# A hybrid decoder layer on eight cores: an 18-slot weight ring, one convolution buffer, squares in the low part's place, whole first transfers, a dense warm-up and a prefix freed tile by tile

## The chip, the cores and the metric

The kernel runs as one program on the 8 NeuronCores of one Trainium2 chip. The sequence of 512 positions is shared out: each core makes the 64 output rows of its own block, and whatever it needs of the positions before it computes again for itself; the cores exchange nothing. The metric is the device time of the slowest core in microseconds (us), as a median over several executions.

## The reference

```
proj = x @ w_in   # x: 512 x 2048, w_in: 2048 x 10752
q, k, v, g_attn, x_rnn, g_rnn, m_attn, m_rnn = split(proj)   # 1024,256,256,1024,2048 x4
attn = sliding_window_attention(q, k, v, sinks, rel_bias)    # window 128, 16 heads, 4 kv heads
y_attn = (attn * silu(g_attn)) @ w_attn_out
h = rg_lru(causal_depthwise_conv(x_rnn, conv_w, conv_b), w_r, b_r, w_i, b_i, lru_lambda)
y_rnn = (h * silu(g_rnn)) @ w_rnn_out
mixed = sigmoid(m_attn) * y_attn + sigmoid(m_rnn) * y_rnn
out = layer_norm(alpha * x + mixed @ w_out, ln_g, ln_b)
```

In `rg_lru`, r and i are sigmoids of block-diagonal products (16 blocks of 128 channels), log a = -8 r softplus(-lambda), a = exp(log a), the input is sqrt(1 - a^2) (i x), and h is the scan h[s] = a[s] h[s-1] + input[s] over the positions. All inputs are float32.

## The kernel before

**The work of a core.** The recurrent path needs every position up to the core's block, so `x_rnn` is computed for all 512 positions (a prefix), in float32r with each operand split into a high part (a rounded copy) and a low part (what the rounding left); a product is three matmuls: high x high, high x low, low x high. `xt` holds the split prefix, 16 k tiles of 128 rows by 512 positions. The other projections are needed for the core's own 64 rows only and are plain float32 matmuls in which the weights are streamed past `x_own`, `attn_t`, `h_own` or `mixed_t`: `own_unit` takes one weight unit (128 x 1024, 512 KB) as two matmuls, one per half of the output columns, into the two halves of the partitions. 208 such units are read, with 32 units of `w_x` (`wx`), 8 of `w_k` and `w_v` together (`kv`) and 8 of x. All of them pass once through a ring `raw` of 16 slots of 512 KB (`RING`), in the order `STREAM`; a table made at build time gives each one its slot and whom it must wait for (`SLOT`, `BEFORE_IT`, `free_after`, `slot_free`). SyncE (SP) issues them one behind the other and waits before each until its slot is free. Late in the program the place of `xt` becomes 16 further slots, `raw_more`: eight after the first and eight after the second half of the last channel tile's product.

**The stages (`STEPS`).** Stage A: while the eight x units arrive, their splits (ScalarE high, VectorE low) feed the products of channel tiles t = 0 and 1; its weights are the first units of `wx`, split into `wx_hi`, `wx_lo` for t = 0 and into `kv_hi`, `kv_lo` for t = 1 (`split_of`). Stage K: keys and values, one kv unit per step, each split by `kv_high` and `kv_low`; behind it own units of q. `kv_high(1)` writes the place from which t = 1 took its second half of weights, and so waits for the end of stage A. `softplus_end`, 15 small operations of VectorE and the scales behind them, stands after `kv_low(4)` and before `kv_low(5)`. Then a round for each channel tile c = 2 to 15, with four steps: half a product, a batch of 5 or 6 own units, the other half, another batch. Beside it runs the recurrence of tile c - 1: gates at step 0 (`recurrent_gates`, six matmuls), `gate_sigmoids` and `decays` at step 1, `norm_square` at step 2, `norm_root` and `recurrence` (with the scan) at step 3; at step 3 also the convolution of tile c (`convolution_begin`, `convolution_taps`) and its split. `rec` and `drive` have two buffers (`NR = 2`), as has the convolved `xc`.

**The tail.** `BEFORE` names the own units that are spread over the rounds (`SHARES`), `HELD` and `TAIL` those that are kept for the end. The last two tiles' recurrences are done only in the tail, and the units of `w_rnn_out` ("rn") for k = 14 and 15 must wait for them; TensorE does gates, the residual and held rn units in the meantime. Then the two branches are merged and turned, and 32 units of `w_out` ("out") follow, the last of them out of the ring; then the layer norm.

**The start.** x unit 0 and the two first wx units are fetched in six pieces: 512 columns of x (256 KB), 256 columns each of two wx units (128 KB, rows of 1 KB), and then the rest. TensorE runs 7 warm-up matmuls of 64 x 64 zeros by 256 columns (`WARM_UP`).

**Waits by bank.** Own units of the groups in `GROUPS` take the two halves of `own_bank` in turn (`bank_turn`); a group's first unit waits until the group two before it has been read. Group ("at", 1) so waits for the sigmoid of group ("ma", 1), which ScalarE does at step 1 of round 10 behind the two gate sigmoids.

## Time and profile before

| | us |
|---|---|
| median of 3 runs | 448.41 (447.3 to 475.05) |
| the profiled execution | 448.3 |
| its span, the slowest core (core 1) | 446.5 |
| spans of the eight cores | 443.7 to 446.5 |
| TensorE busy in the span | 429.2 |
| VectorE, ScalarE busy | 195.1, 210.9 |
| moved by DMA | 139.73 MB |

The span runs from the first to the last instruction of the slowest core; around it lie 1.8 us of the profiled execution's time. Busy time of TensorE counts matmuls from their start to their modelled end, so full slices mean that it waited for nothing, not that it ran at its peak. Everything below is of core 1 where no core is named.

### The profile page before, as it was taken

How to read it: one execution, taken by the hardware profiler on the slowest of the kernel's cores; microseconds unless marked ns; L12 is line 12 of the kernel's file. 1: busy time of each engine (PE TensorE's matmuls, PEld its weight loads, DVE VectorE, ACT ScalarE, POOL GpSimd, SP SyncE). 2: the span in 40 equal slices, each digit the busy share in tenths (PEclk: the TensorE clock that was granted, in tenths of full speed). 3: DMA queues.
4: the chain of work that ended last, by engine and by line, in shares of the span. 5: the costliest groups of instructions: out<-in, count | busy, mean ns of one | idle time of the engine just before them, and what ended most of it. 6: DMA issues, size and time to landing. Idle time of an engine off the chain costs nothing.

```text
span 446.5 us, 5029 instructions; the slowest of 8 cores (443.7 to 446.5 us)
## 1 busy us (share of the span) xinstructions
PE 429.2 (96%) x1920; PEld 241.3 (54%) x1920; DVE 195.1 (44%) x300; ACT 210.9 (47%) x277; POOL 7.2 (2%) x17
## 2 busy tenths in 40 slices
PE   8899999999999999999999999999999999998983
PEld 4674546565555555565656555655555555643321
DVE  3656644546726351534444342625252525443003
ACT  4534159644655554635364544455455555671000
POOL 0000030000000001000000000000000000000000
PEclk9999999999999999999999999999999999999997
DMA  7999999999999999999999999999999999999991
GB/s 225 314 322 342 326 294 307 330 345 335 318 320 348 336 310 300 342 327 343 338 305 322 325 328 295 309 306 321 313 316 304 310 331 317 338 344 327 326 305 54
DMA packets 41043, 139.73 MB, mean 313 GB/s; under 512 B 4683, under 2 KB 7276, under 8 KB 41020
## 3 DMA queue, kind: packets, MB, share of 16 engines
q1 hardware_dynamic: 40220, 137.27, 94.6%
q0 software_dynamic: 800, 2.15, 1.9%
q8 instruction: 15, 0.25, 0.3%
q14 instruction: 8, 0.07, 0.0%
HBM read 138.56 MB, written 0.84 MB: 312 GB/s over the span
## 4 chain that ended last, share of the span: by engine, by line
PE 80%; DMA 12%; DVE 3%; ACT 2%; SPq 2%; issue 1%; DVEq 0%
PE own_bank L940 30%; PE xr_bank L903 13%; PE xr_bank L904 11%; PE xr_bank L905 11%; PE misc L940 5%; DMA raw<-kv_units 4%; DMA raw<-own_units 4%; DMA raw<-x_units 3%; PE gate_bank L951 2%; PE gate_bank L953 2%; PE gate_bank L952 2%; SPq L371 1%; PE own_bank L921 1%; PE misc L980 1%; DVE kv_lo L609 1%
## 5 line engine op out<-in xcount | busy, mean ns | idle before, releaser
L940 PE MATMUL own_bank<-raw,x_own 128*64 128x512 f32 x512 | 115.4, 596 | 0.0
L903 PE MATMUL xr_bank<-xt,wx_hi 128*128 128x512 f32 x240 | 97.6, 407 | 2.3 <-DVE xt L604 2.3
L904 PE MATMUL xr_bank<-xt,wx_hi 128*128 128x512 f32 x240 | 94.2, 392 | 0.0
L905 PE MATMUL xr_bank<-xt,wx_lo 128*128 128x512 f32 x240 | 93.8, 391 | 0.0
L940 PEld LDWEIGHTS own_bank<-raw,x_own 128*64 128x64 f32 x512 | 34.8, 137 | 67.0 <-issue 66.6
L903 PEld LDWEIGHTS xr_bank<-xt,wx_hi 128*128 128x128 f32 x240 | 45.2, 188 | 33.6 <-issue 21.3
L622 DVE SCALAR_TENSOR_TENSOR xc<-xr_bank,lasting_sb,xc 128x511 f32<-128x511 f32 (+2 forms) x48 | 35.9, 748 | 46.2 <-ACT xc L444 45.0
L614 DVE TENSOR_TENSOR wx_lo<-raw,wx_hi 128x1024 fp32r<-128x1024 f32 x29 | 35.4, 1222 | 46.0 <-ACT wx_hi L436 45.9
L905 PEld LDWEIGHTS xr_bank<-xt,wx_lo 128*128 128x128 f32 x240 | 45.2, 188 | 10.0
L904 PEld LDWEIGHTS xr_bank<-xt,wx_hi 128*128 128x128 f32 x240 | 45.3, 189 | 8.5
L463 ACT ACTIVATE rec<-gate_bank,lasting_sb 128x512 f32<-128x512 f32 x16 | 11.0, 688 | 81.2 <-PE gate_bank L953 81.2
L636 DVE TENSOR_TENSOR drive<-drive,xc 128x512 f32<-128x512 f32 x16 | 11.1, 693 | 72.3 <-ACT drive L464 72.3
L444 ACT ACTIVATE xc<-xr_bank,lasting_sb 128x512 f32<-128x512 f32 x16 | 12.4, 774 | 61.9 <-PE xr_bank L905 61.9
L436 ACT ACTIVATE wx_hi<-raw 128x1024 fp32r<-128x1024 f32 x29 | 30.2, 1043 | 1.8 <-DMA raw<-wx_units 1.8
L940 PE MATMUL misc<-raw,h_own 128*64 128x512 f32 x128 | 28.9, 596 | 1.8 <-DVE h_own L660 1.8
L463 ACT ACT_TABLE_LOAD x16 | 20.5, 1283 | 0.3
L472 ACT ACT_TABLE_LOAD x16 | 20.5, 1283 | 0.3
L480 ACT ACT_TABLE_LOAD x16 | 20.5, 1283 | 0.3
L653 DVE TENSOR_TENSOR_SCAN norm<-rec,drive 128x512 f32<-128x512 f32 x16 | 19.6, 1225 | 1.7
L940 PEld LDWEIGHTS misc<-raw,h_own 128*64 128x64 f32 x128 | 8.7, 137 | 18.8 <-issue 16.1
L428 ACT ACTIVATE kv_hi<-raw 128x1024 fp32r<-128x1024 f32 x8 | 8.4, 1055 | 19.0 <-DMA raw<-kv_units 13.9
L940 PE MATMUL own_bank<-raw,mixed_t 128*64 128x512 f32 x64 | 15.0, 598 | 2.2 <-DMA raw<-own_units 2.0
(148 smaller groups left out, 411.3 us busy)
## 6 DMA issues: line engine op xcount, KB each, us to landing
raw<-own_units SPq DMA_DIRECT2D x192, 512.0 KB, 13.1
raw<-wx_units SPq DMA_DIRECT2D x30, 512.0 KB, 12.6
raw_more<-own_units SPq DMA_DIRECT2D x16, 512.0 KB, 15.0
raw<-kv_units SPq DMA_DIRECT2D x8, 512.0 KB, 17.7
raw<-x_units SPq DMA_DIRECT2D x7, 512.0 KB, 13.8
gate_raw<-gate_units SPq DMA_DIRECT2D x16, 128.0 KB, 15.4
ln_gb<-ln POOLq DMA_DIRECT2D x4, 256.0 KB, 10.4
raw<-wx_units SPq DMA_DIRECT2D x2, 384.0 KB, 6.9
```

What stands on the lines that cost most here:

```text
L436: A(split_of(t)[0][:, h, :], raw_of(("wx", t, h)), ACT.Copy).then_inc(wx_hi_ready, 1)
L444: A(xc[:, t % 2, :], xr_bank[:, t % 2, :], ACT.Identity, scale=chan_sb[:, t, 3:4], bias=chan_sb[:, t, 4:5]).then_inc(conv_begun, 1)
L463: A(rec[:, t % NR, :], gate_bank[:, 0, :], ACT.Sigmoid, bias=chan_sb[:, t, 5:6]).then_inc(sig_r_ready, 1)
L472: A(decay_sq[:, :], rec[:, t % NR, :], ACT.Exp, scale=scales[:, 2, t:t + 1]).then_inc(decay_sq_ready, 1)
L480: A(norm[:, :], norm[:, :], ACT.Sqrt).then_inc(norm_ready, 1)
L614: V.tensor_tensor(lo[:, h, :], raw_of(("wx", t, h)), hi[:, h, :], ALU.subtract).then_inc(wx_lo_ready, 1)
L622: V.scalar_tensor_tensor(xc[:, t % 2, back:S], xr_bank[:, t % 2, 0:S - back], chan_sb[:, t, 3 - back:4 - back], xc[:, t % 2, back:S], ALU. ...
L653: V.tensor_tensor_scan(norm[:, :], rec[:, t % NR, :], drive[:, t % NR, :], 0.0, ALU.mult, ALU.add).then_inc(scan_done, 1)
L903: mm(bank, hi, xt[:, k, 0, :], start=(k == 0), stop=False)
L904: mm(bank, hi, xt[:, k, 1, :], start=False, stop=False)
L905: return mm(bank, lo, xt[:, k, 0, :], start=False, stop=(k == KT - 1))
L940: ins = mm(bank[rows], tokens[:, k, :], weights[:, CHUNK * n:CHUNK * n + CHUNK], start=(k == 0 and kind != "out"), stop=(k == last))
```

## The change

- The ring gets 18 slots. To make place, `rec` and `drive` get one buffer instead of two (`NR = 1`), `xc` one (tile 0 borrows `sig_ma`), and `decay_sq` shares its place with `xc_lo`.
- a^2 is no longer an Exp of ScalarE but a product of VectorE (`norm_square`), one per channel tile.
- `gates_done` counts after three of the six gate matmuls and again after six; the first sigmoid waits for three.
- The start: x tile 0 with its weights for both t comes as one unit "first" 0, x tile 1 with its weights as "first" 1, the weights of k tiles 4 to 7 as "first" 2; each is one transfer of 512 KB with rows of 4 KB. VectorE makes the high part of t = 0, ScalarE the rest; `recurrence_first` waits part by part.
- The warm-up is 5 matmuls of 128 x 128 ones by 256 columns.
- kv unit 1 is split in two pieces of 512 columns, and `previous_keys` waits for each.
- Each k tile of `xt` is given back as soon as the last product has used it (`prefix_used`).
- Of rn, 6 units of the second half instead of 8 are spread over the rounds; the two others go into tail step 1. The batches shift with it: in round 10 step 1, two units of group ("at", 0) instead of one now precede the first of ("at", 1).
- The constants with halves are made on the core, so that `lasting` shrinks from 260 to 132 KB.

```diff
-RING = 16
+RING = 18
-BEFORE += [(("rn", p), k) for p in range(2) for k in range(HK)]
-HELD = [(("rn", p), k) for p in range(2) for k in range(HK, KT - 2)]
+BEFORE += [(("rn", p), k) for p in range(2) for k in range(HK - 2 * p)]
+HELD = [(("rn", p), k) for p in range(2) for k in range(HK - 2 * p, KT - 2)]
...
-free += [(DONE["rec", KT - 1, k // HK], RING + k, ("rec", KT - 1, k // HK)) for k in range(KT)]
+free += [(DONE["rec", KT - 1, k // HK] - (HK - 1 - k % HK) / HK, RING + k, ("prefix", k, 0)) for k in range(KT)]
...
-        NR = 2
+        NR = 1
...
-        xc = sb("xc", [P, 2, S])
+        xc = sb("xc", [P, S])
         xc_hi = sb("xc_hi", [P, S], F32R)
-        xc_lo = sb("xc_lo", [P, S], F32R)
+        low_place = ExitStack()
+        xc_lo = sb("xc_lo", [P, S], F32R, where=low_place)
+        low_place.close()
+        decay_sq = sb("decay_sq", [P, S])
...
-        WARM_UP = 7
+        WARM_UP = 5
...
             def gate_sigmoids(t):
-                act.wait_ge(gates_done, t + 1)
+                act.wait_ge(gates_done, 2 * t + 1)
                 if t >= NR:
                     act.wait_ge(scan_done, t - NR + 1)
                 A(rec[:, t % NR, :], gate_bank[:, 0, :], ACT.Sigmoid, bias=chan_sb[:, t, 5:6]).then_inc(sig_r_ready, 1)
+                act.wait_ge(gates_done, 2 * t + 2)
                 A(drive[:, t % NR, :], gate_bank[:, 1, :], ACT.Sigmoid, bias=chan_sb[:, t, 6:7]).then_inc(sig_i_ready, 1)
...
-                A(decay_sq[:, :], rec[:, t % NR, :], ACT.Exp, scale=scales[:, 2, t:t + 1]).then_inc(decay_sq_ready, 1)
...
             def norm_square(t):
+                dve.wait_ge(decay_ready, t + 1)
+                dve.wait_ge(gates_done, 2 * t + 2)
+                dve.wait_ge(gated_x, t + 1)
+                V.tensor_tensor(decay_sq_of(t), rec[:, t % NR, :], rec[:, t % NR, :], ALU.mult).then_inc(decay_sq_ready, 1)
+                dve.wait_ge(tanh_ready, t + 1)
                 dve.wait_ge(decay_sq_ready, t + 1)
-                dve.wait_ge(tanh_ready, t + 1)
...
+            def first_high(u):
+                item = ("first", u, 0)
+                act.wait_ge(landed_sem(item), landed_count(item))
+                if u < 2:
+                    A(xt[:, u, 0, :], raw_of(item)[:, 0:S], ACT.Copy).then_inc(x_hi_ready, 1)
+                for t in (1,) if u < 2 else (0, 1):
+                    hi, lo, whole = first_weights(u, t)
+                    A(hi, whole, ACT.Copy).then_inc(wx_hi_ready, 1)
...
+                if u < 2:
+                    dve.wait_ge(landed_sem(item), landed_count(item))
+                    V.tensor_copy(hi, whole).then_inc(first_hi_ready, 1)
...
-            V.memset(warm, 0.0).then_inc(zeros_ready, 1)
+            V.memset(warm, 1.0).then_inc(warm_ready, 1)
...
-                mm(gate_bank[0:OWN, 0, 0:SPAN], warm[0:OWN, 0:OWN], warm[0:OWN, 0:SPAN], start=True, stop=True)
+                mm(gate_bank[:, 0, 0:SPAN], warm[:, 0:P], warm, start=True, stop=True)
...
-                A(kv_hi[:, u % 2, :], raw_of(("kv", u, 0)), ACT.Copy).then_inc(kv_hi_ready, 1)
+                for cols in kv_pieces(u):
+                    A(kv_hi[:, u % 2, cols], raw_of(("kv", u, 0))[:, cols], ACT.Copy).then_inc(kv_hi_ready, 1)
```

How the instructions move. First SyncE's queue at the start, before; the name left of the arrow is the tile written, the other the tensor read:

```order
L358 DMA raw<-x_units 128x512
L361 DMA raw<-wx_units 128x256 x2
L358 DMA raw<-x_units 128x512
L361 DMA raw<-wx_units 128x768 x2
L371 DMA raw<-x_units 128x1024 x3
L371 DMA raw<-wx_units 128x1024 x2
L371 DMA raw<-x_units 128x1024 x2
L366 DMA lasting_sb<-lasting 128x520
```

and the same place in the changed kernel:

```order
L403 DMA raw<-first_units 128x1024 x2
L403 DMA raw<-x_units 128x1024
L403 DMA raw<-first_units 128x1024
L403 DMA raw<-x_units 128x1024 x2
L403 DMA raw<-wx_units 128x1024 x2
L403 DMA raw<-x_units 128x1024 x2
L398 DMA lasting_sb<-lasting 128x264
```

Six pieces of 1.5 MB together became three whole units, the third of them behind x unit 1; x unit 4, behind the second pair of wx, is the ninth unit of the stream in both.

TensorE's tail before, from the last gates on (`misc<-raw,h_own` are rn units, two matmuls each; `mixed_t` stands for out units; `own_bank<-lasting_sb` is the residual):

```order
L953 MATMUL gate_bank<-xc_hi,gate_lo 128x512
L930 MATMUL own_bank<-lasting_sb,x_own 64x128 x16
L940 MATMUL misc<-raw,h_own 64x512 x18
L958 MATMUL gate_bank<-lasting_sb,mixed 128x128 x4
L940 MATMUL misc<-raw,h_own 64x512 x2
```

and in the changed kernel:

```order
L1031 MATMUL gate_bank<-xc_hi,gate_lo 128x512
L1008 MATMUL own_bank<-lasting_sb,x_own 64x128 x16
L1018 MATMUL misc<-raw,h_own 64x512 x22
L1035 MATMUL gate_bank<-lasting_sb,mixed 128x128 x4
L1018 MATMUL misc<-raw_more,h_own 64x512 x2
```

Two more rn units, four matmuls, stand behind the last gates.

ScalarE's last recurrence before, from its first sigmoid to the root (`rec`, `drive` take the sigmoids, `norm` Tanh and root):

```order
L463 ACTIVATE rec<-gate_bank,lasting_sb 128x512
L464 ACTIVATE drive<-gate_bank,lasting_sb 128x512
L472 ACT_TABLE_LOAD
L472 ACTIVATE decay_sq<-rec,scales 128x512
L475 ACTIVATE norm<-rec,scales 128x512
L476 ACTIVATE rec<-rec,scales 128x512
L480 ACT_TABLE_LOAD
L480 ACTIVATE norm<-norm 128x512
```

and in the changed kernel:

```order
L497 ACTIVATE rec<-gate_bank,lasting_sb 128x512
L499 ACTIVATE drive<-gate_bank,lasting_sb 128x512
L507 ACTIVATE norm<-rec,scales 128x512
L508 ACT_TABLE_LOAD
L508 ACTIVATE rec<-rec,scales 128x512
L512 ACT_TABLE_LOAD
L512 ACTIVATE norm<-norm 128x512
```

One ACTIVATE less; the number of table loads is the same, and the first of the two now stands behind the Tanh.

## Rows read from the trace of the kernel before

**Rows 1.** the page, part 3: packets, MB, share of 16 engines' time.

```profile
q1 hardware_dynamic: 40220, 137.27, 94.6%
```

**Rows 2.** windows of 20 us: length, busy by engine, granted clock, DMA share, GB/s.

```profile
60.00:80.00 20.00, 20.00 (x89) 11.29 (x88) 7.70 (x11) 15.28 (x19) 2.16 (x5) 1.00 1.03 301
380.00:400.00 20.00, 20.00 (x115) 11.59 (x115) 8.85 (x15) 15.17 (x19) 0.00 (x0) 1.00 1.00 339
```

**Rows 3.** what TensorE waited for: us in total, times, longest.

```profile
PE xr_bank L903 <- DVE xt L604: 2.3, 3, 1.3
PE own_bank L940 <- DMA raw<-own_units: 2.0, 4, 1.4
PE misc L940 <- DVE h_own L660: 1.8, 1, 1.8
PE misc L912 <- DVE kv_lo L609: 1.1, 1, 1.1
PE own_bank L940 <- ACT sig_ma L494: 0.8, 1, 0.8
```

**Rows 4.** timeline, the start: start us, us, engine, line, instruction.

```profile
1.99 6.23 PE L1007 MATMUL gate_bank<-g_rnn_t 64*64 64x256 f32 x14 [1.99 <-DVE g_rnn_t L765]
...
8.15 0.79 PE L903 MATMUL xr_bank<-xt,wx_hi 128*128 128x512 f32 x1
...
10.02 0.63 PE L904 MATMUL xr_bank<-xt,kv_hi 128*128 128x512 f32 x1
10.45 0.63 PE L905 MATMUL xr_bank<-xt,kv_lo 128*128 128x512 f32 x1
...
11.40 0.40 PE L905 MATMUL xr_bank<-xt,wx_lo 128*128 128x512 f32 x1
11.64 0.39 PE L903 MATMUL xr_bank<-xt,kv_hi 128*128 128x512 f32 x1
```

**Rows 5.** windows at the start, columns as in rows 2.

```profile
0.00:6.00 6.00, 4.01 (x10) 2.22 (x11) 1.71 (x3) 1.91 (x2) 0.20 (x4) 1.00 0.48 79
7.00:8.00 1.00, 1.00 (x3) 0.23 (x1) 0.55 (x2) 0.78 (x2) 0.00 (x0) 1.00 1.03 412
```

**Rows 6.** timeline of ScalarE: the first split on core 0.

```profile
6.02 0.63 ACT L410 ACTIVATE xt<-raw 128x512 fp32r<-128x512 f32 x1 [4.01 <-DMA raw<-x_units]
```

**Rows 7.** timeline of TensorE: the last stall of the prefix stage.

```profile
23.52 0.50 PE L903 MATMUL xr_bank<-xt,wx_hi 128*128 128x512 f32 x1 [0.15 <-DVE xt L604]
```

**Rows 8.** timeline of VectorE: the low parts of kv units 1, 4 and 5.

```profile
35.90 1.23 DVE L609 TENSOR_TENSOR kv_lo<-raw,kv_hi 128x1024 fp32r<-128x1024 f32 x1 [4.97 <-ACT kv_hi L428]
48.21 1.23 DVE L609 TENSOR_TENSOR kv_lo<-raw,kv_hi 128x1024 fp32r<-128x1024 f32 x1 [2.47 <-ACT kv_hi L428]
53.17 1.22 DVE L609 TENSOR_TENSOR kv_lo<-raw,kv_hi 128x1024 fp32r<-128x1024 f32 x1
```

**Rows 9.** transfers issued in 40:60, then 280:300; last, median us to landing.

```profile
raw<-own_units SPq DMA_DIRECT2D x10, 512.0 KB, 22.3
...
raw<-own_units SPq DMA_DIRECT2D x11, 512.0 KB, 7.7
```

**Rows 10.** timeline of ScalarE and TensorE in the tail.

```profile
394.20 0.69 ACT L463 ACTIVATE rec<-gate_bank,lasting_sb 128x512 f32<-128x512 f32 x1 [1.81 <-PE gate_bank L953]
396.78 0.72 ACT L472 ACTIVATE decay_sq<-rec,scales 128x512 f32<-128x512 f32 x1
...
395.89 5.32 PE L940 MATMUL misc<-raw,h_own 128*64 128x512 f32 x24
```

**Rows 11.** the chain that ended last, its last transfer.

```profile
418.37 19.32 DMA raw<-own_units
```

**Rows 12.** one round: the scan, and the next round's first sigmoid.

```profile
213.31 1.23 DVE L653 TENSOR_TENSOR_SCAN norm<-rec,drive 128x512 f32<-128x512 f32 x1
...
220.80 0.69 ACT L463 ACTIVATE rec<-gate_bank,lasting_sb 128x512 f32<-128x512 f32 x1 [6.74 <-PE gate_bank L953]
```

**Rows 13.** a VectorE product of 512 columns, from the groups by line.

```profile
L636 DVE TENSOR_TENSOR drive<-drive,xc 128x512 f32<-128x512 f32 x16 | 11.1, 693 | 72.3 <-ACT drive L464 72.3
```

More of the change, by code:

```diff
@@ L73 @@
     if c == "A":
-        STREAM.append(("x", j, 0))
-        if j in (0, XU // 2 - 1):
-            STREAM += [("wx", t, int(j > 0)) for t in range(2)]
+        STREAM += [("first", 0, 0), ("first", 1, 0)] if j == 0 else [("x", j, 0)]
+        if j == 1:
+            STREAM.append(("first", 2, 0))
+        if j == XU // 2 - 1:
+            STREAM += [("wx", t, 1) for t in range(2)]
         ITEMS.append(("first", j, 0))
@@ L132, in free_after @@
         return DONE["first", a, 0] - 0.5
+    if kind == "first":
+        return DONE["first", a // 2, 0] - 0.6
     if kind == "kv":
@@ L135, in free_after @@
     if kind == "wx" and a < 2:
[L136 removed]
+        return DONE["first", XU // 2 - 1, 0] - 0.4
     if kind == "wx":
@@ L242, in hybrid_layer @@
         g_attn = g_rnn[:, 0, :]
-        warm = g_rnn_t[:, :, :].rearrange("p k n -> p (k n)")
-        WARM_UP = 7
+        warm = sig_ma[:, 1, 0:SPAN]
+        WARM_UP = 5
         one_hot_sb = g_rnn[0:BUCKETS + 1, 1, 0:SPAN]
@@ L307, in landed_count, with xc_of, decay_sq_of @@
         def landed_count(item):
-            return 16 * (TURN[AT[item]] - (SLOT[AT[item]] in SLOT[:3]))
+            return 16 * TURN[AT[item]]
+        def xc_of(t):
+            return sig_ma[:, 1, :] if t == 0 else xc
+        def decay_sq_of(t):
+            return sig_ma[:, 1, :] if t == 0 else decay_sq[:, :]
         def bank_of(g):
@@ L318, in split_of, with first_weights, kv_pieces @@
             return (kv_hi, kv_lo) if t == 1 else (wx_hi, wx_lo)
+        def first_weights(u, t):
+            n = UK * P if u < 2 else 2 * UK * P
+            whole = raw_of(("first", u, 0))
+            whole = whole[:, S + n * t:S + n * t + n] if u < 2 else whole[:, n * t:n * t + n]
+            hi, lo = split_of(t)
+            return hi[:, 0, UK * P * u:UK * P * u + n], lo[:, 0, UK * P * u:UK * P * u + n], whole
+        def kv_pieces(u):
+            return [slice(0, CHUNK), slice(CHUNK, UNIT)] if u == 1 else [slice(0, UNIT)]
         def read_of(g):
@@ L340, in slot_free @@
                     sp_eng.wait_ge(items_done, DONE["keys", a, 0])
+                elif kind == "prefix":
+                    if a % HK < HK - 1:
+                        sp_eng.wait_ge(prefix_used, a - a // HK + 1)
+                    else:
+                        sp_eng.wait_ge(items_done, DONE["rec", KT - 1, a // HK])
                 else:
@@ L347, in _ @@
                     src = x_units[a]
+                elif kind == "first":
+                    src = first_units[a]
                 elif kind == "kv":
@@ L512, in _ @@
                     if j == 0:
-                        for piece in range(2):
-                            x_high_first(piece)
-                            wx_high_first(piece, 0)
-                            wx_high_first(piece, 1)
+                        first_high(0)
+                        first_high(1)
                     else:
                         x_high(j)
+                    if j == 1:
+                        first_high(2)
                     if j == XU // 2 - 1:
@@ L769, in _ @@
                     if j == 0:
-                        for piece in range(2):
-                            x_low_first(piece)
-                            wx_low_first(piece, 0)
-                            wx_low_first(piece, 1)
+                        first_low(0)
+                        first_low(1)
                     else:
                         x_low(j)
+                    if j == 1:
+                        first_low(2)
                     if j == XU // 2 - 1:
@@ L850, in _ @@
                 for g in GROUPS:
-                    if READ_AT.get(g) == step and g[0] == "q":
-                        dve.wait_ge(items_done, DONE["own", g, KT - 1])
-                        V.tensor_copy(q_tok, own_bank[:, bank_turn(g)[0], :]).then_inc(bank_read[bank_turn(g)[0]], 1)
-                    if READ_AT.get(g) == step and g[0] == "at":
+                    if READ_AT.get(g) == step:
                         attention_branch(g[1])
@@ L905, in recurrence_part, with recurrence_first @@
                 return mm(bank, lo, xt[:, k, 0, :], start=False, stop=(k == KT - 1))
+            def recurrence_first(t):
+                hi, lo = (part[:, 0, 0:P] for part in split_of(t))
+                bank = xr_bank[:, t % 2, :]
+                if t == 0:
+                    pe.wait_ge(first_hi_ready, 1)
+                    pe.wait_ge(x_hi_ready, 1)
+                else:
+                    pe.wait_ge(wx_hi_ready, 1)
+                mm(bank, hi, xt[:, 0, 0, :], start=True, stop=False)
+                pe.wait_ge(wx_lo_ready, t + 1)
+                mm(bank, lo, xt[:, 0, 0, :], start=False, stop=False)
+                if t == 0:
+                    pe.wait_ge(x_lo_ready, 1)
+                mm(bank, hi, xt[:, 0, 1, :], start=False, stop=False)
             def previous_keys(u):
```

170 lines of the change are left out of this document (92 added, 78 removed).

## Prediction

> **What bounds the kernel now.** I read the page first, then windows, then the waits of TensorE, and then the timelines around each wait. The page names two suspects at once: TensorE is busy 429.2 us of 446.5 (96%), and the queue of SyncE's transfers fills 94.6% of the DMA engines' time [rows 1]. The windows show the same: of the 17 windows of 20 us from 60 to 400 us, 16 have TensorE busy for 20.00 us of 20 (the other lacks the 0.8 of sig_ma below), and the DMA share in them is 1.03 to 0.97 [rows 2], the first and the last of them. Which of the two leads is told by two other views. TensorE waits for a transfer 2.0 us in all, 4 times, and all of it in the last 15 us [rows 3]. And the time from a transfer's issue to its landing falls from 22.3 us (issued at 40 to 60 us) to 7.7 us (280 to 300 us) [rows 9]: with one unit in 1.6 us (524 KB at 330 GB/s) some 14 of 16 slots are in flight early and only 5 later, so that some 11 hold landed data. The DMA is ahead there and is held back by slots, and TensorE leads. Early and in the tail it is the other way about. So only what lies on TensorE's line counts: the start, and the waits of [rows 3], 2.3 (xt) + 2.0 (transfers) + 1.8 (h_own) + 1.1 (kv_lo) + 0.8 (sig_ma) = 8.0 us.
>
> **The change part by part.**
>
> *Start.* Now the warm-up fills TensorE from 1.99 to 8.2 us, the first real matmul starts at 8.15, and from one start to the next it is 0.43 us (10.02 to 10.45), later 0.24 (11.40 to 11.64) [rows 4]; six intervals are long. The granted clock column says 1.00 throughout; the intervals say that this is 1.2 GHz and then 2.4 GHz, after 6.2 us of small warm-up matmuls that did not raise it and 2.7 us of dense ones. The new warm-up is shorter (5 matmuls at 0.87 us, the old ones' time each, are 4.3 us; a zeroing of 256 instead of 1024 columns starts it 0.6 us earlier), ends near 5.7 us, and is dense. So the first real matmul could start near 5.8 us at the full clock: 2.3 + 6 x 0.2 = 3.6 us earlier. But that isn't what the stage's end hangs on. The last stall of stage A, at 23.52 us, waits for the low part of x unit 4 [rows 7], the ninth unit, and behind it TensorE has 48 matmuls, 11 us, without a stall. The end of A moves only as far as that unit's landing moves. At the start the DMA delivers 79 GB/s on average in the first 6 us, 0.47 MB in all, against 412 GB/s from 7 to 8 us [rows 5]. This is when the first x piece and the pieces with rows of 1 KB are under way. With whole units at half of 412 GB/s from 1.7 us on, 0.9 MB would be there by 6 us, 0.42 MB more, which at 330 GB/s is 1.3 us; at all of 412 from 2.8 us on it would be 1.32 MB, 0.85 more, 2.5 us. So the term lies between 0 (the same slow start) and 2.5 us, and I take 1.3, the middle, since no row tells the ends apart.
>
> The Trainium skill, DMA: Bandwidth & Descriptors, Specifications, says that transfers reach line rate from 512 B on. By this rule the rows of 1 KB cost nothing and the start's term is 0; the trace's 79 GB/s in that window doesn't look like it, but it can't tell row length from a cold start.
>
> *kv unit 1.* Its high part waits for the end of A, its low part runs 35.90 to 37.13, and TensorE waits 1.1 us for it [rows 3, 8]. In two pieces and with a high part about as long as the low one's 1.23, the first piece is ready after half of the work of both engines, 1.2 us earlier; the wait becomes 0 to 0.2, gain 1.0. What is late next: `kv_low(4)` waits for its unit's landing (48.21), behind it stand 3.7 us of softplus work, and `kv_low(5)` follows at 53.17 and releases TensorE at 54.4 [rows 8]. On core 1 TensorE has nothing left to do by then, so that there the gain in K is what the landing of kv 4 gains: the start's 1.3 plus 0.4 (128 KB less of constants at 330 GB/s) plus 0.1 (one scale less). I count 0.5 for kv on core 1 and up to 1.0 on others.
>
> *sig_ma.* The 0.8 us [rows 3] go: two units instead of one stand before the group that waits (0.88 us, 5.32/6 [rows 10]), and the first gate sigmoid starts three matmuls (0.7 us) earlier. Gain 0.8.
>
> *h_own.* In the tail TensorE has 5.32 us of rn units [rows 10] and then waits 1.8 us [rows 3] for the last recurrence. Two more units are 1.77 us of work, taken from before the gates, so the chain starts that much earlier. The chain itself: first sigmoid 0.7 earlier, no decay_sq between (0.7) [rows 10]; but then a product of 0.69 [rows 13] stands ahead of the sum on VectorE, which the table load of 1.28 us ahead of the root covered; 1.42 us for both is 0.2 to 0.3 more than that. Net 1.0 earlier. Cover: 1.77 + 1.0 against the wait of 1.8, so 1.0 us of slack. Gain 1.8. The product in the other 15 rounds lies on VectorE, which is busy 44%; it costs nothing as long as the scan stays ahead, and ScalarE is relieved by 16 x 0.72.
>
> *Single buffers.* The first sigmoid now waits for the scan of the tile before. That scan ends at 214.54, the sigmoid starts at 220.80 [rows 12]: 6.3 us of slack, against 0.7 us more work on VectorE. Cost 0; if the slack were gone, 14 rounds would pay each microsecond.
>
> *Ring and prefix.* Between 60 and 360 us two more slots change nothing, TensorE leads. They let the DMA enter the tail two units further on: 3.2 us. The last transfer takes 19.32 us from issue [rows 11], the DMA is saturated from 380 us on [rows 2], and TensorE waits 2.0 us for the last units. TensorE's own gain before the tail is 1.3 + 0.5 + 0.8 = 2.6 us and 1.8 in it, with the waits 2.0 gone 6.4; the DMA's is 2.6 + 3.2 and a few tenths from the prefix tiles given back one by one, 6.1. So 1.7 of the 2.0 us go and 0.3 stay. Without the two slots nearly all of the other gains would have turned into waits for transfers here.
>
> *Sum.* 1.3 + 0.5 + 0.8 + 1.8 + 1.7 = 6.1 us. From the span of 446.5 that is 440.4, and with 1.8 us around it 442.2. The other cores (443.7 to 445.6) have smaller waits to lose and come out at 438 to 440; I round the slowest to 442.0. The profiled execution (448.3) is the median of the runs (448.41) within 0.1.
>
> **The rivals.**
>
> *A: the start is slow whatever the rows are.* On core 0 even the first piece, with rows of 2 KB and nothing before it, is split only at 6.02 us, after 4.01 us of waiting for it [rows 6]; that speaks for a cold start. Against it: the average of [rows 5] has the 1 KB pieces in it. Then the start's term is 0: 442.0 + 1.3 = 443.3. This is also what the skill's rule in the part on the start comes to.
>
> *B: the start pays in full.* If the DMA delivers at full rate from 3 us on, the ninth unit lands 2.5 us earlier and the clock is up: 1.2 more, and kv's full 1.0 on all cores, 0.5 more. With one unit less in the way at the end, some 0.9 more: 442.0 - 2.6 = 439.4.
>
> *C: the DMA is the bound of the whole.* Its share is near 1 all along [rows 2]. Then slots bring nothing, and only fewer bytes (0.4), the start (1.3) and the prefix (0.4) count: 448.3 - 2.1 = 446.2. Against it: landing times of 7.7 us [rows 9], which a bound queue wouldn't show.
>
> *D: slower, the round's chain.* With one `rec`, `drive` and `xc` and the square on VectorE, the next round's sigmoid waits for the scan, the gates for the sigmoid, and TensorE for both. It decides from 6.3 us (the slack of [rows 12]) plus 0.45 us of delay per round (6.1 / 14); a microsecond more costs 14: 456. For it speaks only that four things now share one place; against it that the chain's new work is 0.7 us.
>
> **How the numbers follow.** Forecast 0.47, A 0.20, B 0.18, C 0.11, D 0.04. The time is the forecast's, 442.0. A difference of 2% (9.0 us, 439.4) is about what a measurement of this kernel can tell from no change. Faster by more than that: B, most of it at its edge, and a little of the forecast: 0.18. Slower by over 2%: D, 0.03. Within 2%: 0.79. The range 438.3 to 446.0 takes in A, B and nearly all of C, and the bounds of the start's term, 0 to 2.5.
>
> **What would show each step.** Right: first real matmul near 6 us with intervals of 0.23 from the start; the wait for x unit 4 longer than now, not gone, since TensorE comes earlier to it; no wait for kv_lo at kv unit 1, one of some tenths at unit 5; no waits for sig_ma and h_own; less than 1 us for transfers in the tail, with the last issue near 412 us. Wrong: x unit 4 split no earlier than at 21 us (A); waits for transfers of over 2 us in the tail (the ring's term fails); a scan that ends less than 1 us before the next first sigmoid, or waits for gates in the rounds (D).

## The result, and the profile after

The changed kernel takes 443.88 us (median of 6 runs, 442.53 to 445.87); the kernel before 449.36 us (median of 6 runs, the three shown above among them). The ratio is 0.9886, with a 95% interval of 0.9852 to 0.9920: 1.1% faster, which is the class "no change by 2%". Forecast was 442.0 us. In some executions the cores of a die run at a lower granted clock and take longer (475.05 us in one of the six of the kernel before); every ratio here leaves these out and the medians keep them, so a ratio is not quite the quotient of the medians beside it. The profiled execution took 443.41 us, with a span of 441.6 on core 1, again the slowest (446.5 before); the other cores are at 439.4 to 441.0.

The page's queue and the windows look as they did [rows 1, 2]; TensorE now has a hole of 0.75 us between 380 and 400 us.

```profile
q1 hardware_dynamic: 39788, 137.14, 94.6%
```

```profile
60.00:80.00 20.00, 20.00 (x90) 11.53 (x86) 7.82 (x12) 15.35 (x18) 0.00 (x0) 1.00 1.03 314
380.00:400.00 20.00, 19.25 (x112) 8.45 (x112) 11.49 (x20) 10.72 (x13) 0.00 (x0) 1.00 1.00 340
```

What TensorE of core 1 waited for (us in total, times, longest), beside [rows 3]: kv_lo went from 1.1 to 0.2 and sig_ma from 0.8 to nothing (the 1.2 us is the warm-up's wait for its zeroing); but h_own kept 0.8 of 1.8, and the transfers 1.8 of 2.0.

```profile
PE xr_bank L964 <- DVE xt L643: 2.1, 3, 1.0
PE own_bank L1018 <- DMA raw<-own_units: 1.8, 5, 0.7
PE xr_bank L964 <- DVE xt L633: 1.3, 1, 1.3
PE gate_bank L1084 <- DVE sig_ma L825: 1.2, 1, 1.2
...
PE misc L1018 <- DVE h_own L704: 0.8, 1, 0.8
...
PE misc L990 <- DVE kv_lo L649: 0.2, 1, 0.2
```

The start, as a timeline of TensorE on core 1, beside [rows 4]. The first real matmul comes at 6.43 instead of 8.15 us, and from 7.40 on one starts 0.24 us after the other: 2.4 GHz at once.

```profile
1.19 4.63 PE L1084 MATMUL gate_bank<-sig_ma 128*128 128x256 f32 x10 [1.19 <-DVE sig_ma L825]
6.43 0.47 PE L977 MATMUL xr_bank<-xt,wx_hi 128*128 128x512 f32 x1 [0.60 <-ACT xt L445]
...
7.40 0.40 PE L977 MATMUL xr_bank<-xt,kv_hi 128*128 128x512 f32 x1
7.64 0.39 PE L979 MATMUL xr_bank<-xt,kv_lo 128*128 128x512 f32 x1
```

The windows at the start, for [rows 5]: 168 GB/s in the first 6 us instead of 79, but 303 instead of 412 in the eighth.

```profile
0.00:6.00 6.00, 4.63 (x10) 3.20 (x10) 0.58 (x3) 1.63 (x2) 0.20 (x4) 1.00 0.57 168
7.00:8.00 1.00, 1.00 (x5) 0.63 (x4) 0.45 (x3) 0.00 (x0) 0.00 (x0) 1.00 1.07 303
```

The first split on core 0 (6.02 us in [rows 6]), and the release by x unit 4 on core 1 (23.52 us in [rows 7]):

```profile
4.18 0.63 ACT L445 ACTIVATE xt<-raw 128x512 fp32r<-128x512 f32 x1 [2.16 <-DMA raw<-first_units]
```

```profile
22.07 0.50 PE L964 MATMUL xr_bank<-xt,wx_hi 128*128 128x512 f32 x1 [0.20 <-DVE xt L643]
```

kv unit 1's low part ([rows 8]) now runs in two pieces, from 34.05 us on instead of 35.90; unit 4's runs at 44.74 instead of 48.21, and unit 5's at 49.61 instead of 53.17:

```profile
34.05 1.29 DVE L649 TENSOR_TENSOR kv_lo<-raw,kv_hi 128x512 fp32r<-128x512 f32 x2 [5.09 <-ACT kv_hi L462]
...
44.74 1.23 DVE L649 TENSOR_TENSOR kv_lo<-raw,kv_hi 128x1024 fp32r<-128x1024 f32 x1 [1.74 <-ACT kv_hi L462]
...
49.61 1.22 DVE L649 TENSOR_TENSOR kv_lo<-raw,kv_hi 128x1024 fp32r<-128x1024 f32 x1
```

Median times from issue to landing for transfers issued at 40 to 60 us, then at 280 to 300 us ([rows 9]). The first is as it was, the second went from 7.7 to 14.3 us (over the eight cores from 7.1 to 10.8 us before to 8.4 to 14.3 after): more of the units in the ring are still under way.

```profile
raw<-own_units SPq DMA_DIRECT2D x9, 512.0 KB, 22.8
...
raw<-own_units SPq DMA_DIRECT2D x10, 512.0 KB, 14.3
```

The tail, ScalarE and then TensorE ([rows 10]). Gates of the last tile start at 386.89 us (392.49 before). What is new is the first row: the sigmoid's table is loaded after the wait of 2.81 us, not during it.

```profile
388.30 1.28 ACT L497 ACT_TABLE_LOAD   x1 [2.81 <-DVE norm L697]
389.60 0.69 ACT L497 ACTIVATE rec<-gate_bank,lasting_sb 128x512 f32<-128x512 f32 x1
```

```profile
390.29 7.04 PE L1018 MATMUL misc<-raw,h_own 128*64 128x512 f32 x32
398.08 2.79 PE L1018 MATMUL misc<-raw,h_own 128*64 128x512 f32 x12 [0.76 <-DVE h_own L704]
```

The end of the chain ([rows 11]): the last transfer leaves 3.4 us earlier and takes 1.5 us less; in the rounds ([rows 12]) the scan still ends well ahead of the next sigmoid, and the product of [rows 13] keeps its duration.

```profile
414.92 17.86 DMA raw<-own_units
432.91 1.09 PE own_bank L1018 x4
```

```profile
209.63 1.23 DVE L697 TENSOR_TENSOR_SCAN norm<-rec,drive 128x512 f32<-128x512 f32 x1
```

```profile
210.94 1.28 ACT L497 ACT_TABLE_LOAD   x1 [1.87 <-DVE norm L697]
216.43 0.69 ACT L497 ACTIVATE rec<-gate_bank,lasting_sb 128x512 f32<-128x512 f32 x1 [4.21 <-PE gate_bank L1031]
```

```profile
L677 DVE TENSOR_TENSOR drive<-drive,xc 128x512 f32<-128x512 f32 x15 | 10.4, 693 | 65.5 <-ACT drive L499 65.5
```

**Where the time came from.** Four marks of TensorE cut the run: the first key matmul (end of stage A), the first key matmul of kv unit 5 ("keys' mark"), the gates of the last tile, and the first moments matmul, 6.5 us from the end. The stretches between them, as means over the eight cores where no core is named, in us:

```
kernel              end of A   to keys   to last   to        moments
                               mark      gates     moments   at
before              33.78      19.68     337.95    46.46     437.86
after               33.47      18.64     335.12    46.29     433.51
after, core 1       33.13      18.64     335.12    48.23     435.12
before, core 1      34.54      19.90     338.05    47.46     439.95
```

The last stretch is the one that puzzles. Two of its waits went in part, and it is about as long as before, although only two units, 1.77 us, were added to it. The experiments are mostly about this stretch.

### The profile page after: what moved, and what is told of

Read it like the earlier page. It is cut to its first block, busy times and chain, and to the rows that moved or that the text cites. A ratio compares the mean times of both kernels' runs of the same rounds, so it can differ in the third digit from the quotient of the medians.

```text
span 441.6 us, 5047 instructions; the slowest of 8 cores (439.4 to 441.6 us)
## 1 busy us (share of the span) xinstructions
PE 426.5 (97%) x1916; PEld 240.4 (54%) x1916; DVE 206.9 (47%) x325; ACT 202.2 (46%) x262; POOL 7.2 (2%) x17
## 2 busy tenths in 40 slices
DMA packets 40611, 139.59 MB, mean 316 GB/s; under 512 B 4635, under 2 KB 7100, under 8 KB 40588
## 4 chain that ended last, share of the span: by engine, by line
PE 85%; DMA 7%; DVE 3%; ACT 2%; SPq 1%; issue 1%; DVEq 0%; ACTq 0%
PE own_bank L1018 32%; PE xr_bank L964 14%; PE xr_bank L965 12%; PE xr_bank L966 12%; DMA raw<-own_units 4%; PE misc L1018 4%; DMA raw<-x_units 3%; PE own_bank L999 2%; PE gate_bank L1030 2%; PE gate_bank L1031 2%; PE gate_bank L1029 2%; SPq L403 1%; PE misc L990 1%; PE misc L992 1%; PE misc L991 1%
## 5 line engine op out<-in xcount | busy, mean ns | idle before, releaser
L663 DVE SCALAR_TENSOR_TENSOR xc<-xr_bank,lasting_sb,xc 128x511 f32<-128x511 f32 (+2 forms) x45 | 33.7, 748 | 47.5 <-ACT xc L478 46.4
L497 ACT ACT_TABLE_LOAD x16 | 20.5, 1283 | 28.5 <-DVE norm L697 28.5
L1018 PE MATMUL misc<-raw,h_own 128*64 128x512 f32 x124 | 27.8, 595 | 0.8 <-DVE h_own L704 0.8
L508 ACT ACT_TABLE_LOAD x16 | 20.5, 1283 | 0.3
L512 ACT ACT_TABLE_LOAD x16 | 20.5, 1283 | 0.3
L1018 PE MATMUL own_bank<-raw,mixed_t 128*64 128x512 f32 x68 | 16.3, 600 | 2.0 <-DMA raw<-own_units 1.8
L462 ACT ACTIVATE kv_hi<-raw 128x1024 fp32r<-128x1024 f32 (+1 forms) x9 | 8.6, 962 | 17.4 <-DMA raw<-kv_units 11.7
```

The costliest lines, as they stand in the source:

```text
L497: A(rec[:, t % NR, :], gate_bank[:, 0, :], ACT.Sigmoid, bias=chan_sb[:, t, 5:6]).then_inc(sig_r_ready, 1)
L508: A(rec[:, t % NR, :], rec[:, t % NR, :], ACT.Exp, scale=scales[:, 0, t:t + 1]).then_inc(decay_ready, 1)
L512: A(norm[:, :], norm[:, :], ACT.Sqrt).then_inc(norm_ready, 1)
L663: V.scalar_tensor_tensor(xc_of(t)[:, back:S], xr_bank[:, t % 2, 0:S - back], chan_sb[:, t, 3 - back:4 - back], xc_of(t)[:, back:S], ALU.mu ...
L1018: ins = mm(bank[rows], tokens[:, k, :], weights[:, CHUNK * n:CHUNK * n + CHUNK], start=(k == 0 and kind != "out"), stop=(k == last))
```

## The experiments

Twelve runs in three batches, each batch on a chip of its own, with the kernel before timed beside it: 451.27 us there in the first, 448.34 in the second, 450.95 in the third. Ratios are to that. Since the gain differs from chip to chip, times are compared within a batch. My theory at that point: TensorE's own line and the stream of 139.6 MB end within a few us of one another, and the later one decides. The rivals: TensorE alone decides (what it saves is saved), or the transfers alone.

**1. The changed kernel again (first batch).** No edit.

> The changed kernel once more, as the measure for the three beside it. My theory: the end of stage A moves with the landing of x unit 4 and so differs from run to run and core to core (33 to 34 us, and later on a core whose transfers stall), while everything behind it is fixed: on every core TensorE goes from the first key product to the last gates in 353.7 to 353.8 us, and then waits 0.7 to 0.8 us for h_own. Rival: these numbers were of one execution only and vary too.

449.47 us, ratio 0.9973 (0.9961 to 0.9984). On this chip the same program gains 0.3%, not 1.1%. Up to the last gates the cores need 0.9 us more than on the first chip (means: A 33.47, then 19.03 and 335.61; from A to the gates 353.75 to 355.81 us, so the "fixed" 353.7 to 353.8 of my expectation held on two cores only), since some wait for kv_lo, up to three times and 1.4 us in all. The last stretch is 51.84 us instead of 46.29, and TensorE waits for transfers 4.3 us on average over the cores instead of 0.7. Core 1's waits:

```profile
PE own_bank L1018 <- DMA raw<-own_units: 4.5, 13, 1.2
...
PE misc L1018 <- DVE h_own L704: 0.8, 1, 0.8
```

What differs is the rate, seen in the window from 20 to 100 us of core 1; first chip, then this one:

```profile
20.00:100.00 80.00, 79.64 (x359) 47.01 (x359) 46.92 (x79) 43.29 (x53) 4.96 (x9) 1.00 1.01 328
```

```profile
20.00:100.00 80.00, 78.10 (x349) 46.10 (x349) 45.80 (x78) 42.63 (x52) 4.97 (x9) 1.00 1.00 316
```

Means over the eight cores are 326 and 317 GB/s. The DMA share is 1.00 to 1.01 in both, so in these windows a full share says nothing of the rate.

**2. The ring back to 16 slots (first batch).**

```diff
-RING = 18
+RING = 16
```

> The changed kernel with 16 slots instead of 18. My theory: nothing changes up to the tail, and there the DMA comes later by up to two units (3.2 us), less what it had not gained in the first place: waits of TensorE for transfers grow from 0.7 us (mean of the cores) to 2 to 3 us, and the time by 1.0 to 2.5 us. Rival (the DMA leads all along, ring depth is worth nothing): waits for transfers in the tail and the time stay within 0.3 us of the kernel with 18.

450.4 us, ratio 0.9984 (0.9958 to 1.0009), against 0.9973 for the changed kernel: the intervals overlap, so the two slots are worth 0.1% or nothing here. Moments come at 439.59 us on average (439.95 with 18). Transfers issued at 280 to 300 us land after 13.7 us instead of 17.6: the two slots lengthen the queue of transfers in flight, and the last units land no earlier. Of the 1.0 to 2.5 us that I expected nothing is seen, and the waits for transfers (4.1 against 4.3 us) are the rival's. Where the stream is the bound, slots do not shorten it. On the first chip this wasn't tried.

**3. The two held units back before the gates (first batch).**

```diff
-BEFORE += [(("rn", p), k) for p in range(2) for k in range(HK - 2 * p)]
-HELD = [(("rn", p), k) for p in range(2) for k in range(HK - 2 * p, KT - 2)]
+BEFORE += [(("rn", p), k) for p in range(2) for k in range(HK)]
+HELD = [(("rn", p), k) for p in range(2) for k in range(HK, KT - 2)]
```

> The changed kernel with two rn units fewer held for the tail, batches as they were. My theory: the wait for h_own grows from 0.75 by 1.77 to 2.5 us; the wait for sig_ma comes back in part (one unit less of cover, but the first sigmoid is 0.7 us earlier): 0 to 0.2 us. Some of it is hidden, since waits for transfers behind it shrink: time 0.8 to 1.8 us more. Rival (the chain got no shorter and the wait hangs on something else): the wait for h_own stays near 0.8.

449.7 us, ratio 0.9976 (0.9955 to 0.9996): no difference, where I expected 0.8 to 1.8 us more. The waits show what happened, core 1:

```profile
PE misc L1018 <- DVE h_own L704: 2.5, 1, 2.5
...
PE own_bank L1018 <- DMA raw<-own_units: 1.5, 6, 0.6
...
PE own_bank L1018 <- ACT sig_ma L526: 0.3, 1, 0.3
```

2.5 us for h_own and 0.3 for sig_ma in the place of 0.8 and 0, and 1.5 for transfers (mean of the cores) in the place of 4.3. What TensorE doesn't lose to h_own it loses to transfers, and the other way about. The wait had a second price: on six of the eight cores the 12 matmuls behind it take 4.3 to 4.5 us instead of 2.8, at the 1.2 GHz level (granted clock 0.72 to 0.84 from 402 to 408 us). Core 3:

```profile
402.69 4.49 PE L1018 MATMUL misc<-raw,h_own 128*64 128x512 f32 x12 [2.47 <-DVE h_own L704]
```

Even these 1.7 us don't show in the time; the stream hides them too.

**4. The sigmoid's table ahead of the wait (first batch).** A sigmoid of one column at the end of step 3 makes the table be loaded before ScalarE waits for the scan (`spare` is a new 128 x 1 tile, written once at the start).

```diff
                     convolved_high(c)
+                    A(spare[:, :], spare[:, :], ACT.Sigmoid)
```

> The changed kernel with one tiny Sigmoid of ScalarE (128x1) at the end of step 3 of each round, so that the sigmoid table is loaded before the wait for the scan and not behind it. My theory: with one buffer the table load stands behind that wait, and in the tail the first sigmoid starts 1.0 us late by it; now it starts 1.0 to 1.7 us earlier after the last gates begin (0.95 to 1.7 instead of 2.7 us behind), the wait for h_own is gone (0 instead of 0.75), and the time falls by 0 to 0.75 us, less where the last transfers are late anyway. Rival (the sigmoid waits for the scan itself): no change in the wait for h_own.

449.81 us, ratio 0.9963 (0.9942 to 0.9984). The wait for h_own is 0 on all eight cores, so without the late table load there is none; and the time is the same, since the waits for transfers now add up to 5.3 us on average.

**5. Last units at half width (second batch).**

```diff
+                if s >= len(STREAM) - 16:
+                    sp_eng.dma_start(raw_of(item)[:, 0:CHUNK], src[:, 0:CHUNK]).then_inc(landed_sem(item), 16)
+                    continue
```

> The changed kernel with only the left 512 columns of the last 16 units of w_out fetched (4.2 MB less; these units' right halves hold what lay there before). My theory: the end hangs on the DMA on all or most cores, so all waits for transfers in the tail go (0 instead of 0.7 us on a fast chip, 4.4 us on a slow one), and the time falls by just these waits, to TensorE's own line: the span after the last gates is 46.0 us plus the end. Rival (TensorE's line is the bound and the transfer waits are small change): less than 0.5 us on any chip.

442.45 us (4 runs), ratio 0.9876 (0.9830 to 0.9922). There is no wait for transfers on any core, and the last stretch is 44.90 to 44.92 us on all eight: that is TensorE's own pace, with the h_own wait of 0.7 in it. I expected 46.0. So in the profile of the changed kernel on the first chip, transfers cost 46.29 - 44.91 = 1.4 us on average and 3.3 us on core 1, where the waits view shows 0.7 and 1.8. A wait costs some 0.2 us more than that view says: units with a wait of 0.16 us start 1.24 us apart, and a unit alone takes 0.86 (7.04 - 5.32, halved). The rest is in gaps too small for the view. In the first batch transfers cost 51.84 - 44.91 = 6.9 us.

**6. Both edits at once (third batch).**

> Two edits together: the last 16 units of w_out are fetched at half width (4.2 MB less; the right halves of these units then hold older data), so that no transfer is late, and the sigmoid's table is loaded ahead of the last scan's wait. By my theory the table is worth its whole wait once the transfers give way: waits for h_own and transfers are 0 on all cores, gates(15) to the first moments matmul is 0.7 us shorter than in the half-width run alone (44.9 us there on core 1), and spans lie at 437 to 439 us, ratio 0.983 to 0.987. The rival (the price moves to another wait of TensorE in the tail) leaves that stretch at 44.9 us and the ratio at 0.988.

440.75 us, ratio 0.9776 (0.9760 to 0.9793), beside 449.51 us for the changed kernel on this chip (run 10). The stretch is 43.94 to 43.95 us on all cores, 0.96 less than without the table edit (run 5, on another chip, where all eight cores agree as closely). Its waits on core 1 are the start's and the moments':

```profile
PE xr_bank L970 <- DVE xt L649: 3.4, 4, 1.2
PE xr_bank L970 <- DVE xt L639: 1.4, 1, 1.4
PE gate_bank L1090 <- DVE sig_ma L831: 1.2, 1, 1.2
PE misc L1198 <- DVE moments L940: 1.1, 1, 1.1
PE misc L996 <- DVE kv_lo L655: 0.2, 1, 0.2
```

The first sigmoid of the tail now starts 1.43 us behind the start of the last gates (387.95 us) instead of 2.71, and what holds it is the scan itself:

```profile
389.38 0.69 ACT L501 ACTIVATE rec<-gate_bank,lasting_sb 128x512 f32<-128x512 f32 x1 [1.31 <-DVE norm L703]
```

With the stream out of the way the table is worth 1.0 us; with it in the way, nothing (run 4). The ratio is below the 0.983 to 0.987 that I expected. The rival "the price moves to another wait" holds only as far as that wait is for transfers.

**7. Without the norm weights' transfers (second batch).** 1 MB of the core's transfers, from the first half of the run, is left out; a constant stands in its place, and the result differs.

```diff
-                    pool.dma_start(ln_gb[OWN * half:OWN * half + OWN, n, :, :].rearrange("p a n -> p (a n)"),
-                                   ln[n, half].partition_broadcast(OWN)).then_inc(last_landed, 16)
+            nc.gpsimd.memset(ln_gb[:, :, :, :], 1.0).then_inc(last_landed, 1)
```

> The changed kernel without the four transfers of the norm's weights, 1 MB written to 128 partitions (a constant stands in their place). They are long done by 180 us. My theory: on a chip where TensorE waits over 3 us for transfers in the tail, the end comes 3 us earlier (1.05 MB at 330 GB/s), since the DMA is the bound from the start to the end; where it waits 0.7 us, by no more than that. Rival (the DMA catches up in the middle, so that what it does before 300 us costs nothing): no change anywhere.

443.45 us, ratio 0.9904 (0.9870 to 0.9939); the last stretch is 46.01 us, 1.1 over TensorE's own. The batch has no run of the changed kernel itself, so this one is inconclusive alone; run 12 gives the answer.

**8. The first three units in pieces again (second batch).** Same 1.5 MB, each unit as three transfers with rows of 2, 1 and 1 KB; the semaphores of these units, changed to count three landings, are left out of the cut.

```diff
+                if kind == "first":
+                    for cols in (slice(0, S), slice(S, S + UK * P), slice(S + UK * P, UNIT)):
+                        sp_eng.dma_start(raw_of(item)[:, cols], src[:, cols]).then_inc(landed_sem(item), 16)
```

> The changed kernel with each of the three first units fetched in three pieces (512 columns, then twice 256, rows of 2 KB and 1 KB), all waits and the order as they are. Theory of the prediction (rows of 1 KB were slow, worth 1.3 us): the end of stage A comes 1 to 2 us later on the mean of the cores. Rival (the start is cold whatever the rows are): the same end of stage A within 0.4 us, 33.5 us in the mean.

445.37 us, ratio 0.9941 (0.9918 to 0.9964). The first windows of core 3, this kernel and then run 7:

```profile
0.00:6.00 6.00, 4.45 (x12) 3.20 (x12) 1.57 (x5) 2.22 (x3) 0.20 (x4) 1.00 0.64 104
6.00:20.00 14.00, 10.32 (x31) 7.30 (x31) 8.82 (x17) 7.21 (x9) 0.00 (x0) 0.76 1.00 321
```

```profile
0.00:6.00 6.00, 4.81 (x13) 3.77 (x14) 1.83 (x6) 2.23 (x3) 0.20 (x4) 1.00 0.71 182
6.00:20.00 14.00, 9.46 (x40) 6.77 (x38) 9.30 (x16) 7.61 (x10) 0.00 (x0) 1.00 0.98 311
```

Over the cores the first 6 us bring 88 to 162 GB/s, against 148 to 196 in run 7 (means 115 and 171), and stage A ends at 34.11 us on average, against 33.04 (33.35 in run 5). That is 0.8 to 1.1 us later, at the lower end of my theory's 1 to 2 and above the rival's 0.4. Part of it is not the landing but the clock: on cores 1 and 3 TensorE stalls for 3.57 and 3.07 us, and behind these stalls some 15 and 12 matmuls come 0.43 us apart (1.2 GHz; granted clock 0.76 above). And a fast start is not all: the kernel before, with 79 GB/s in its first 6 us, ended stage A at 33.81 us on this chip (run 9), earlier than this one. The Trainium skill, DMA: Bandwidth & Descriptors, Specifications, has transfers at line rate from 512 B on; by that these rows of 1 KB should cost nothing, and the measured rates say that in the first 6 us pieces cost a third of the rate on the mean. The edit changes row length and number of transfers together, so which of the two it is stays open.

**9. The kernel before, profiled (second batch).**

> The kernel before, for a profile on the same chip as the three beside it. My theory (both bounds are near each other, and which one holds the end depends on what the chip's DMA delivers): where TensorE waits over 3 us for transfers in the changed kernel, here it waits about 2 us, and landing times at 280 to 300 us are above 12 us instead of 7.7. On a chip with a faster DMA all is as in the first profile. Rival: the waits in the tail do not go with the DMA's rate between 20 and 100 us.

447.12 us; marks 33.81, 19.65, 337.92, 46.07. These are the first chip's within 0.4 us, so the table above isn't one execution's chance; landing times at 280 to 300 us are the first chip's too (7.5 us on core 1), as I expected of a chip with the faster DMA.

**10. The changed kernel again (third batch).**

> The changed kernel once more, as the measure for the other three of this batch. If its end hangs on TensorE's line and on the transfers about equally, the PE waits for transfers in the tail are the number that decides its time: 0 to 2 us on a core as in its first trace give a ratio of 0.988 to 0.991 to the kernel before, 3 to 6 us as in the first batch give 0.996 to 0.998. The sum of 'h_own' and transfer waits on a core moves with the rate in the window 280:340.

449.51 us, ratio 0.9972 (0.9957 to 0.9986), transfer waits 3.9 us on average: the second of the two cases that the expectation gave. They don't go with the rate from 280 to 340 us, which is 326 GB/s on core 1 and was 327 on the first chip; what differs is the rate from 20 to 100 us (318 against 328), and the lag is carried to the end.

**11. kv unit 1 split in one piece (third batch).**

```diff
-            return [slice(0, CHUNK), slice(CHUNK, UNIT)] if u == 1 else [slice(0, UNIT)]
+            return [slice(0, UNIT)]
```

> kv unit 1 split in one piece again, as before the change. The wait for kv_lo returns to about 1.1 us (0 to 0.2 in the first trace after), so the fifth kv unit's matmuls are 0.7 to 1.1 us later against the end of stage A. By the theory that two lines are nearly equal, the sum of the transfer waits in the tail falls by what the kv wait grows, and the time rises by 0 to 0.7 us (ratio to the changed kernel 1.000 to 1.0015). By the rival that TensorE alone sets the end, the time rises by the whole 0.9 us (1.002), with transfer waits as they were.

449.59 us, ratio 0.9967 (0.9952 to 0.9983): the time of run 10. kv_lo costs 1.1 us again (1.7 on core 3), the keys' mark comes 0.89 us later against the end of A (19.65 and 18.76), and the last stretch is 0.84 us shorter (50.66 and 51.50). A microsecond lost at 40 us was given back at 430.

**12. A version meant to beat both (third batch).** The table edit, and the norm weights fetched as 2 x 16 KB in the place of 1 MB, spread over the partitions by matmuls with a choosing matrix (the making of `pick` and `ln_parts` on GpSimd is left out of the cut):

```diff
-                    pool.dma_start(ln_gb[OWN * half:OWN * half + OWN, n, :, :].rearrange("p a n -> p (a n)"),
-                                   ln[n, half].partition_broadcast(OWN)).then_inc(last_landed, 16)
+                pool.dma_start(ln_rows[rows, :], ln.rearrange("n h (p c) -> (n h p) c", p=2)).then_inc(last_landed, 16)
...
+            def spread_rows(i):
+                mm(xr_bank[:, i % 2, :], pick[:, i, :, :].rearrange("k h m -> k (h m)"), ln_parts[:, :], start=True, stop=True).then_inc(ln_ready, 1)
```

> A version meant to beat both: the table ahead of the wait, and the norm weights no longer fetched 64 times over (1 MB, 0.7% of the core's transfers) but as 2 x 16 KB, and spread to the 128 partitions by four matmuls of 512 columns; two of these stand in the tail (0.4 to 0.8 us of TensorE), two behind the moments, and ScalarE copies two banks (1.2 us, while it is idle). By the two-line theory: transfer waits in the tail 2 to 3 us fewer than with the preload alone (mean 5.3 us in the first batch), h_own wait 0, time 0.5 to 2.5 us below the changed kernel of this batch (ratio to it 0.995 to 0.999) on a chip where that one waits for transfers, and 0 to 0.5 below where it hardly waits. If the time does not fall although the waits for transfers do, the matmuls and their semaphores cost what they save.

446.2 us, ratio 0.9901 (0.9884 to 0.9918); the changed kernel beside it has 0.9972 (0.9957 to 0.9986). That is 3.3 us less, more than the 0.5 to 2.5 that I expected. 1.01 MB fewer (138.58 instead of 139.59) at 318 GB/s are 3.2 us, nearly all of it, and the table edit alone was worth nothing where transfers are late (run 4): on this chip the stream decides. Transfer waits are 1.7 us on average. Two of the matmuls, in the tail on core 4:

```profile
396.61 0.73 PE L1101 MATMUL xr_bank<-ln_parts,pick 40*128 40x512 f32 x2
```

How it does on a chip like the first wasn't tried.

## Why the prediction was right or wrong

The time fell in the range and the class was right (442.0 forecast, 443.88 measured; the profiled execution lost 4.9 us of the 6.1 forecast). The sum came out near because errors of both signs stand in it. The terms, from the marks: the wait for h_own cost 2.1 us before (from the last gates to the first turn of `mixed` 13.27 us, against 12.94 in run 6, which has no wait but two units of 1.77 us more), so TensorE's own last stretch was 43.95 - 1.77 + 2.1 = 44.28 us before, and is 44.91 after (run 5). The round with the wait for sig_ma took 23.49 us, and takes 22.48.

```
term            forecast   core 1   mean of 8 cores
start           1.3        1.41     0.31
kv unit 1       0.5        1.26     1.04
sig_ma          0.8        1.01     1.01
h_own           1.8        1.14     1.14
tail transfers  1.7        -0.14    0.80
not assigned    0          0.15     0.05
sum             6.1        4.83     4.35
```

*Start.* On core 1 the mechanism was right, with the clock and the rate of the first 6 us as said (first matmul near 6 us, 0.24 apart), and x unit 4 released TensorE 1.45 us earlier. On most cores the step "the end of A moves only as far as that unit's landing moves" was wrong: of the kernel before only cores 1 and 3 wait for x unit 4 at all, on the others the last stall ends at 13.5 to 14.8 us and TensorE runs through from there. After the change five cores wait for it, until 21.5 to 22.4 us. The bytes by 20 us hardly differ (261 to 276 GB/s after, 255 to 268 before; the means differ by 6 GB/s, which is 0.1 MB or 0.3 us): what was gained in 6 us was mostly given back in the next 14 (346 GB/s before, 306 after, on core 1). And part of the gain went to the clock. On cores 0, 4 and 7 of the changed kernel, some 7 to 12 matmuls come 0.43 us apart, with a granted clock of 0.90, 0.88 and 0.76 from 6 to 20 us; on no core of the kernel before is it below 1.00 there. Core 7 so ends A 2.57 us later than before:

```profile
13.79 0.79 PE L964 MATMUL xr_bank<-xt,wx_hi 128*128 128x512 f32 x1 [3.42 <-DVE xt L643]
14.38 0.63 PE L965 MATMUL xr_bank<-xt,wx_hi 128*128 128x512 f32 x1
14.81 0.63 PE L966 MATMUL xr_bank<-xt,wx_lo 128*128 128x512 f32 x1
```

Rival A fell as a mechanism (a split at 4.18 us instead of 6.02, and run 8), but its time, 443.3, is nearer to the measured one than the forecast's.

*kv unit 1.* The size was off, by the cap of 0.5: I let unit 4 gain no more than 1.8 us at its landing, but its low part came 3.5 us earlier, and unit 5's behind the softplus 3.6, so neither held TensorE, and the keys' mark gained its whole 1.0 to 1.3 us. Run 11 has its size, 0.89, and its worth on a chip that waits for transfers, nothing.

*h_own.* This step failed. I had the first sigmoid 0.7 us earlier against the gates; it came 1.0 later (2.71 us behind them instead of 1.71). With one buffer the sigmoid waits for the scan, and the table load stands directly ahead of the sigmoid and behind its wait, so 1.28 us that used to pass during the wait came after it. The other 0.4 of these 1.7 us is the wait for the scan itself (1.43 us behind the gates in run 6, where the load is out of the way). From the sigmoid to the rn matmul that waits for h_own the chain got 0.35 us shorter (8.83 to 8.48 us). The sentence "cost 0" for single buffers was right for the rounds (4.21 us of idle time are left ahead of the sigmoid there) and wrong for the tail, where gates follow sooner. The Trainium skill, ScalarE: Activation LUTs, What ACT_TABLE_LOAD costs, gives 1283 ns for the load, and 1380 ns of drain with it; the trace agrees on the load (1.28 us), and the sigmoid starts 1.30 us after the load does, with no further drain. Runs 4 and 6 show the mechanism: the wait goes to 0, and 0.96 us come back once no transfer is late.

*Tail transfers.* "So 1.7 of the 2.0 us go" failed on the forecast's own core, where transfers cost as much as before (-0.14). The forecast let TensorE's line gain 4.4 us and the stream 6.1; they gained 5.0 and 4.9 (the last transfer landed at 437.69 and lands at 432.78 us). I reckoned the two slots as 3.2 us of lead, and they were 2 units more in flight: the landing time at 280 us grew from 7.7 to 14.3 us on core 1, which is about those 3.2 and the 3.0 that TensorE comes earlier (on the mean of the cores it grew by 3), and in run 2 two slots less shortened it by 3.9 us and cost no time that can be told from none. "So only what lies on TensorE's line counts" holds on the first chip up to the last gates; in the tail the stream is late again, and there each microsecond that TensorE gains must be gained by the stream as well. It was rival C in part: on the first chip the transfers cost 1.4 us on average, on two others 6.6 to 6.9, and there C's 0.5% comes nearer to the measured 0.3% than the forecast's 1.4%. Rival D had nothing for it.

*Open.* No run takes back the warm-up, the square on VectorE or the freeing of `xt` tile by tile alone, and the ring of 16 slots ran only where the stream decides, so what each of these gave on the first chip isn't shown. Nor is it shown why the chips differ.

## What to carry to other kernels

When two resources are both busy over 90%, work out where each would end if the other were free, and take a gain on one only up to that point; a run with fewer bytes shows the one, a run of the same program on a slower chip the other. When a buffer is dropped and a wait on another engine comes to stand before an activation, look what else stands behind that wait: a table load does, unless a small activation pulls it ahead.

## What the runs showed that was not expected

The same program gains 1.1% on one chip and 0.3% on two others; the DMA share is 1.00 on all, and the rates from 20 to 100 us are 328 against 316 and 318 GB/s on core 1. Stalls cost more than their length: some 0.2 us each beside what the waits view says, and more where the 1.2 GHz level followed, as after 3.42 us in stage A (granted clock 0.55 from 14 to 20 us on core 7) and after 2.5 us in the tail of run 3, but not after the 1.8 us of the kernel before at the same place. And taking pieces instead of whole units for the same bytes costs up to half of the rate of the first 6 us (88 to 162 GB/s against 148 to 196).
